# Buffers moved behind small ones, a smaller first weight piece and idle products in a two-block transformer kernel

## What was changed

The small buffers C, cols, st, bcs, trig and posi are declared first, with a new unused buffer of 296 floats per partition behind them, so that raw, whi, wlo, x, xn, xh and xl come after them, and G, zh, zl and all later ones directly after xl. In the opening the first half of the first weight unit is rounded in two pieces of 512 floats, and subtracted in two pieces, the first ahead of the spread of the norm; the first projection waits for the first piece alone, and for the second at its second slice. TensorE gets five products whose result nobody reads: three at the very start on a buffer set to one, two between the spread of the norm and the first projection.

```diff
@@ buffers @@
+        C = sb("C", [P, N_CONST])
+        cols = sb("cols", [P, 2, P])
+        st = sb("st", [P, N_ST])
+        bcs = sb("bcs", [P, 240])
+        trig = sb("trig", [P, 2, NT, 16])
+        posi = sb("posi", [P, NT], I32)
+        sb("to_line", [P, 296])
         raw = sb("raw", [P, RAW, UNIT])
...
         xl = sb("xl", [P, KT, T], F32R)
-        C = sb("C", [P, N_CONST])
-        cols = sb("cols", [P, 2, P])
-        st = sb("st", [P, N_ST])
-        bcs = sb("bcs", [P, 240])
-        trig = sb("trig", [P, 2, NT, 16])
-        posi = sb("posi", [P, NT], I32)
@@ scalar, first_norm @@
-                hi(0, parts=(0,))
+                act.wait_ge(S("first_half"), 16)
+                nc.scalar.activation(whi[:, 0, 0:512], raw[:, 0, 0:512], ACT.Copy).then_inc(S("first_hi"), 1)
+                nc.scalar.activation(whi[:, 0, 512:1024], raw[:, 0, 512:1024], ACT.Copy).then_inc(hi_done, 1)
                 high(range(2))
@@ vector, first_norm @@
+                nc.vector.memset(rbc[:], 1.0).then_inc(S("warm"), 1)
                 dve.wait_ge(*past("na", "ss", NT))
...
+                dve.wait_ge(S("first_hi"), 1)
+                nc.vector.tensor_tensor(wlo[:, 0, 0:512], raw[:, 0, 0:512], whi[:, 0, 0:512].bitcast(F32), ALU.subtract)\
+                    .then_inc(S("first_lo"), 1)
                 spread("na")
                 dve.wait_ge(S("cols_done"), 1)
                 scaled(range(2))
-                lo(0, parts=(0,))
-                low(range(2))
+                low((0,))
+                dve.wait_ge(hi_done, 1)
+                nc.vector.tensor_tensor(wlo[:, 0, 512:1024], raw[:, 0, 512:1024], whi[:, 0, 512:1024].bitcast(F32), ALU.subtract)\
+                    .then_inc(lo_done, 1)
+                low((1,))
@@ tensor, fm @@
-                    pe.wait_ge(lo_done, 2 * (g + apart * half) + 1 if i is None else i * 8 + (2 * (g + apart * half) + 1))
+                    if first and not half:
+                        pe.wait_ge(S("first_lo"), 1)
+                    else:
+                        pe.wait_ge(lo_done, 2 * (g + apart * half) + 1 if i is None else i * 8 + (2 * (g + apart * half) + 1))
...
+                        if first and k == 1:
+                            pe.wait_ge(lo_done, 1)
@@ tensor, the opening @@
+            def warm(a, b):
+
+                mm(ps[:, 2, :], a, b, start=True, stop=True)
+
+            pe.wait_ge(S("warm"), 1)
+            for _ in range(3):
+                warm(rbc[:, 0:P], rbc[:].unsqueeze(1).to_broadcast([P, 2, T]))
             pe.wait_ge(S("const_in"), 32)
...
             spread("na")
+            for _ in range(2):
+                warm(ident, ident.unsqueeze(1).to_broadcast([P, 4, P]))
             pe.wait_ge(S("cols_done"), 1)
```

More of the change, by code:

```diff
@@ L1940, in tm_rows, with fm @@
                         after(n)
-            def fm(g, j, h_, l_, i=None, free=True, each=None, between=None, inside=None, after=None, apart=1):
+            def fm(g, j, h_, l_, i=None, free=True, each=None, between=None, inside=None, after=None, apart=1, first=False):
                 if free:
@@ L2087, in _ @@
             for p in range(6):
-                fm(U_QKV + 2 * p, J_QKV + p, xh, xl, each="na" if p == 0 else None,
+                fm(U_QKV + 2 * p, J_QKV + p, xh, xl, each="na" if p == 0 else None, first=p == 0,
                    inside=(lambda: turn_x("na", 1, x, None)) if p == 0 else None, after=lambda k: delta(8 * p + k))
```

## What the kernel has to compute

```python
def first_block(x, ...):
    x = x + gated_deltanet_mixer(rms_norm(x, a_norm_g[0]), a_w_in[0], ...)
    shared = shared_kv(x, kv_norm_g, w_kv)
    x = x + moba_mixer(rms_norm(x, b_norm_g[0]), b_w_in[0], b_w_out[0], *shared, rel_bias)
    return rms_norm(x, final_norm_g)

def second_block(x, positions, ...):
    for layer in range(DEPTH):          # 2
        h = rms_norm_2(x, norm_g)
        x = x + (even_mixer(h, positions, *mp) if layer % 2 == 0 else odd_mixer(h, *mp))
        x = x + swiglu(rms_norm_2(x, f_norm), w_gate, w_up, w_down)
    return x

def swiglu(h, w_gate, w_up, w_down):
    return (jax.nn.silu(h @ w_gate) * (h @ w_up)) @ w_down
```

## Where the time went without the edit

| what | before |
| --- | --- |
| median of three runs (lowest to highest) | 952.58 us (951.58 to 954.92) |
| the profiled execution: its own time, its span | 954.44 us, 952.6 us |
| TensorE products, share of the span | 925.1 us, 97% |
| VectorE, ScalarE, share of the span | 64%, 52% |
| the chain that ended last: TensorE, VectorE, ScalarE | 87%, 7%, 3% |
| high by low products (L1880), weight 512 columns, stationary xh / hTh / zh: count, mean | 528, 390 ns / 176, 395 ns / 128, 395 ns |
| high by low products (L1880), 256 columns, moving xl / zl: count, mean | 384, 285 ns / 64, 281 ns |
| TensorE busy 12 to 18 us / 18 to 24 us: time (products) | 5.22 us (25) / 5.68 us (48), granted clock 1.00 in both |

### One profiled run, no edit

One profiled execution on the slowest core, in us unless ns is written; L12 is line 12 of the kernel. 1 busy time (PEld: TensorE's weight loads), 2 busy tenths in 40 slices (PEclk: granted clock), 3 DMA queues, 4 the chain that ended last, 5 costly groups with the idle time before them and its releaser, 6 DMA issues.

```text
span 952.6 us, 13974 instructions
## 1 busy us (share of the span) xinstructions
PE 925.1 (97%) x5264; PEld 786.6 (83%) x5264; DVE 610.0 (64%) x1037; ACT 497.1 (52%) x867; POOL 31.1 (3%) x43
## 2 busy tenths in 40 slices
PE   5999989999999999899999999999999999999998
PEld 5899989799989898677888888887776788888886
DVE  4787967776566687867654454546887665554443
ACT  4478342464566576666544444535586654444431
POOL 1001000000000012100000000010000000000000
PEclk9999989999999999999999999999999999999999
DMA  9454331356533545314555655555444266555550
GB/s 327 139 174 145 96 104 45 111 183 218 175 134 133 162 146 196 110 45 133 178 176 178 191 192 188 177 177 174 140 132 134 92 198 191 181 176 179 183 190 22
DMA packets 106293, 148.22 MB, mean 156 GB/s; under 512 B 12564, under 2 KB 59344, under 8 KB 106112
## 3 DMA queue, kind: packets, MB, share of 16 engines
q1 hardware_dynamic: 102014, 145.34, 47.2%
q0 software_dynamic: 704, 1.77, 0.5%
q10 hardware_dynamic: 3522, 0.39, 0.3%
HBM read 146.03 MB, written 1.45 MB: 155 GB/s over the span
## 4 chain that ended last, share of the span: by engine, by line
PE 87%; DVE 7%; ACT 3%; issue 1%; DMA 1%; ACTq 0%; SPq 0%; DVEq 0%
PE ps L1879 25%; PE ps L1881 24%; PE ps L1880 24%; PE ps L1974 4%; DVE wlo L1159 3%; ACT whi L641 1%; PE ps L2111 1%; PE ps L2105 1%; PE ps L2259 1%; DVE G L1324 1%; PE ps L2467 0%; PE ps L2498 0%; DMA C<-in_consts 0%; PE ps L2046 0%; PE ps L2065 0%
## 5 line engine op out<-in xcount | busy, mean ns | idle before, releaser
L1159 DVE TENSOR_TENSOR wlo<-raw,whi 128x1024 fp32r<-128x1024 f32 (+1 forms) x272 | 321.3, 1222 | 213.4 <-ACT whi L641 213.1
L641 ACT ACTIVATE whi<-raw 128x1024 fp32r<-128x1024 f32 (+1 forms) x272 | 271.2, 1045 | 270.9 <-PE ps L1881 270.7
L1879 PE MATMUL ps<-whi,xh 128*128 128x512 f32 (+1 forms) x544 | 217.7, 400 | 1.3 <-DVE wlo L1159 1.0
L1881 PE MATMUL ps<-whi,xl 128*128 128x512 f32 (+1 forms) x544 | 211.9, 389 | 0.0
L1880 PE MATMUL ps<-wlo,xh 128*128 128x512 f32 (+1 forms) x544 | 211.5, 389 | 0.0
L1879 PEld LDWEIGHTS ps<-whi,xh 128*128 128x128 f32 x544 | 102.2, 188 | 23.1 <-issue 3.4
L1881 PEld LDWEIGHTS ps<-whi,xl 128*128 128x128 f32 x544 | 102.1, 188 | 21.4
L1880 PEld LDWEIGHTS ps<-wlo,xh 128*128 128x128 f32 x544 | 102.4, 188 | 18.6
L1879 PE MATMUL ps<-xh,whi 128*128 128x256 f32 x384 | 112.5, 293 | 3.3 <-DVE xl L1225 3.0
L1880 PE MATMUL ps<-xl,whi 128*128 128x256 f32 x384 | 109.6, 285 | 0.0
L1881 PE MATMUL ps<-xh,wlo 128*128 128x256 f32 x384 | 109.5, 285 | 0.0
(11 more groups left out here) (391 smaller groups left out, 1178.1 us busy)
## 6 DMA issues: line engine op xcount, KB each, us to landing
raw<-in_l_w_gate SPq DMA_DIRECT2D x44, 512.0 KB, 3.9
raw<-in_l_w_up SPq DMA_DIRECT2D x44, 512.0 KB, 4.9
raw<-in_l_w_down SPq DMA_DIRECT2D x44, 512.0 KB, 4.6
raw<-in_l_w_in SPq DMA_DIRECT2D x36, 512.0 KB, 4.5
raw<-in_a_w_in SPq DMA_DIRECT2D x32, 512.0 KB, 4.7
raw<-in_w_kv SPq DMA_DIRECT2D x16, 512.0 KB, 4.9
raw<-in_b_w_in SPq DMA_DIRECT2D x16, 512.0 KB, 4.4
raw<-in_l_w_o SPq DMA_DIRECT2D x16, 512.0 KB, 4.3
```

The source lines that it names most:

```text
L641: nc.scalar.activation(whi[:, g % HIGH, a], raw[:, g % RAW, a], ACT.Copy).then_inc(hi_done, 1)
L1159: nc.vector.tensor_tensor(wlo[:, g % LOW, a], raw[:, g % RAW, a], whi[:, g % HIGH, a].bitcast(F32), ALU.subtract).then_inc(lo_done, 1)
L1879: mm(o_, a_h, b_h, start=start, stop=False, skip_group_check=True)
L1881: return mm(o_, a_l, b_h, start=False, stop=stop, skip_group_check=True)
```

## A guess before measuring

The prediction took TensorE to bound the kernel nearly everywhere. From 952.6 us it took 5.9 us for the placement and 2.7 us for the opening, giving 944.0 us, range 940.8 to 949.8.

## Timing with the edit

Faster: a run takes 0.68% less time than it did.

The changed kernel takes 946.72 us (945.2 to 947.16, five runs) against 952.62 us before (951.58 to 954.92, five runs): a ratio of 0.9932, interval 0.9919 to 0.9944, so about 5.9 us less. The profiled execution took 945.2 us by its own time, with a span of 943.3 us. It is one of the quick ones, and that of before one of the long ones, so the two spans lie 9.3 us apart.

A forecast was written before the change was run, and what follows sets the result against it.

The forecast's parts named there:

- the part given to each idle product: Opening: two ahead of the first projection bring faster products forward, up to 2.4 us; three at the start fit before the constants.
- the sum: Whole kernel: 952.6 us less 5.9 for moved buffers and 2.7 for the new opening gives 944.0 us.
- the placement: 512-column products holding hTh, hTl, zh or zl: moved buffers remove their slower pace, 5.9 us; 950 us if nothing happens.
- the opening's: Start of the kernel: smaller first piece and idle products start the projection earlier and faster, 2.7 us in all.
- The first theory: Products holding zh or hTh: their place in a partition alone slows them; buffers moved alone give 227 ns a step.
- the 960 us expected: Everything behind the unused buffer 32 bytes earlier: hT, z and x products at 233 ns, 13 us above the change.
- the products with z: Products holding zh or zl: share the 395 ns mean of hTh and hTl, against 389 with xh; within the 5.9 us.
- the faster pace: First 24 projection products: about 219 ns each until 17.8 us, later ones 120; bringing this forward is worth up to 2.4 us.

## Afterwards

### Why the prediction was right, and where its steps were wrong

The forecast was 944.0 us, with 940.8 to 949.8 as the range, from 952.6 us; measured were 946.72 us, 5.9 us less than before. The direction and the range held. TensorE is busy for 97% of the span before and 98% after, so a shorter step and an earlier start did reach the end. Inside that, the part given to each idle product was wrong. No run shows the 5.9 us that the sum takes for the placement: the buffers moved alone gained 4.0 us, and in the traces the steps with hT give 3.3 us and those with z 1.1. That term was 1.9 us too large and the opening's 0.75 us too small, so that the sum came near is in part luck.

**The main cause.** The larger part of the gain, 4.0 us when the buffers alone were moved, comes of how many bytes are declared between the two operands of a product. Before, the small buffers were declared between the weights, x, xh and xl on the one side and zh, zl, hTh and hTl on the other, and a 512-column product that held hT started every 233 ns, one that held xh every 227. The change takes them out from between: 520 steps with hT save 3.3 us and those with z 1.1 us. Adding nothing but 32 unused bytes behind posi to the kernel before brought hT to 226 ns and the kernel to 950.12 us (ratio 0.9963), while putting 32 bytes between the weights and the rest of the changed kernel brought hT back to 234 ns, xh to 234 ns too, and the kernel to 955.23 us. By the declared sizes, the distance from the weights to hTh, counted from that of the kernel before, is slow at 0, fast at 32 bytes more, fast without the 15,048 bytes of the small buffers, and slow at 32 bytes more than that; that to xh is fast as it was and slow at 32 bytes more. So it is not a matter of near or far, but after how many bytes the pattern repeats was not shown.

**The step that failed: a place that is slow by itself.** The first theory, and the 960 us expected with all these buffers moved by 32 bytes, held that the place of the stationary operand counts alone. With 32 bytes fewer declared ahead of all of them the step stayed at 227 ns with xh and 226 with hT and the kernel took 948.09 us. Of the two places tried, neither is slow by itself; what counts is what lies between the two operands of a product, which that edit left as it was. Where it did change for all activations, with 32 bytes between the weights and the rest, the kernel took 955.23 us.

**A term mis-sized: the products with z.** Their mean duration before was 395 ns, the same as with hT; at the difference of about 6.5 ns a step between hT and xh in the earlier trace rows, 384 of them would save 2.5 us. They gave 1.1 us. Only the z projection that runs alone fell to 227 ns; the other three have attention products among them and stay above 230. In such stretches the products with xh, with the same buffers declared between them and the weights in both kernels, also took 229 to 232 ns: with the attention products mixed in, neither came down to 227.

**A term left out.** The 256-column products, in which the weights are stationary and the activation streams, go the other way: with z streaming they went from 119.2 to 120.7 ns a step, 0.3 us lost. In the kernel with the weights set apart from the rest those with xh streaming took 117 ns. The gain on 512 columns outweighs this. All in all the placement was put at 5.9 us and gave 4.0 by itself.

**The opening: the faster pace was the right lever, the size too small, the part of each idle product wrong.** The prediction counted 2.7 us, and the trace shows 3.45 us at the start of the second weight unit. It took part of the first 24 products to stay at the slower pace; all of them ran at about 120 ns. Without the idle products they again ran at 213 ns for their first 3.6 us, the second unit came 1.8 us later and the kernel took 947.68 us in its one run. The pace goes with TensorE's granted clock: with the old opening and 32 unused bytes behind posi it was 0.50 from 13.1 to 16.4 us, where these products started 213 ns apart, and 1.00 from 16.5 us, where they started 120 ns apart. The 1.00 that the table of the kernel before gives for 12 to 18 us does not speak against it: in that trace the first record of the clock stands at 17.8 us, and the time ahead of it was counted as 1.00. Before, TensorE had idled for 3 us ahead of these products; now it worked from 1.2 us on, and its longest gap ahead of them was 0.74 us.

The prediction let the two idle products behind the spread of the norm bring the faster pace forward, and gave the three at the very start no part in it. The trace shows the pace reached before those two began: the records of the first three start 0.85 us apart, the eight transposes of x at 6.48 us took 1.15 us where they had taken 1.97, and the records of the last two, at 8.92 us, start 0.43 us apart. The first three brought it; the last two can only have kept it. That it can be lost again is shown by the old opening with 32 unused bytes behind posi, where the granted clock was 1.00 while TensorE idled from 9.7 to 12.7 us and 0.50 from 13.1 us; whether the shorter gap of the new opening needed the two was not tried. Without the first three, in the kernel before and in the change without its idle products, the same transposes are TensorE's first work, and took 1.97 us in both.

**The sum.** The prediction added up to 8.6 us. The two profiled executions differ by 9.3, of which 1.3 is a stretch near 124 us at a granted clock of 0.51 that only the one of before had, and 0.6 a single wait for wlo near 650 us (0.81 us from one product to the next, against 0.23). The timed medians differ by 5.9 us, and executions of equal mean clock by about 7. The median of the kernel before was 952.62 us over the five runs of that comparison and 953.67 and 953.8 us over eight and fourteen later ones, and in the session of the 953.67 the moved buffers alone gained 4.0 us and the new opening alone 3.3; so the change is probably worth more than the 5.9. A part of the spread lies in the old opening, which varies by itself: in the kernel with only 32 unused bytes added behind posi, the same old opening turned to the faster pace at 16.4 us and not at 17.6, and its second transposes began 0.75 us earlier. How the rest is divided over the timed executions is open.

### What to carry to other kernels

Where TensorE's products run back to back, look at the step from start to start for each stationary buffer: two buffers in products of the same shape with a few nanoseconds between them (233 ns with hTh, 226 with xh here) are a reason to look at what is declared between each and the buffer that streams past it. Try 32 unused bytes there: behind posi they gained 0.4% of the kernel, and behind the weights of the changed kernel they cost all that it had gained. At an opening, products that nobody reads are worth trying where TensorE would otherwise idle while data arrives: here the last ended at 10.8 us, ahead of the first slice of xl at 11.4, the ones at the very start brought the faster pace, and all five together moved the start of the second unit from 20.55 to 18.71 us.

### What was not expected of the hardware

The time of a product depends on how many bytes are declared between its two operands: 233 ns against 227 ns a step for 512 columns (hT before and after), with the sign reversed for 256 columns (117 ns with 32 bytes between the weights and the rest, 120 in the change). Those differ in more than the number of columns, as there the weights stand still and the activation streams, so which of the two turns the sign is open. For hT the difference is 6.4 ns of 227. What in the hardware it comes of was not tried, nor were shifts other than those of 32 bytes and of the small buffers as a whole.
